# Two-layer pooling and RWKV-7 trunk: four token-half blocks in one row of slots, with merges and norms laid in as fillers

## The edit

The token blocks are regrouped into four blocks k of two token blocks each: k = 0, 1 are the halves of layer 0, k = 2, 3 those of layer 1. Each has 16 slots, and the 64 slots follow each other with no barrier or drain between them. The pooling, gates and `w_ada` columns of a block, its merge (`ma`, `mb`), output projection (`o`), norm (`n`, `b`), residual (`X`), and the next use's norm and modulation (`I`, `M`) are one list of fillers: those of block k run in the slots of block k+1 where they depend on its end, and the merge of block 3 runs behind the last slot. All activations are kept transposed (channels on partitions); the sums of squares and the spreading of the norm over partitions are small matmuls, and the PE transposes are gone. The output projection goes to DRAM (`oT`) and is read back for the residual. A weight tile serves two token blocks where it served four in layer 0, and tiles of `w_br` and `w_out` serve one. The ring of filler weights has 3 tiles in both layers (4 and 3 before), and some scan buffers now share memory. The x input, weights and output are laid out anew on the host side.

```diff
-BIGCAP = 102784
-HSZ = 32768
-
-NDW = (4, 3)
+BIGCAP = 103264
+
+NDW = 3
+NAW = 8
+NOB = 3
+NSQ = {"O": 3, "I": 2}
 NAMES = ("k", "v", "r", "z")
 WBASE = {"r": R0, "k": K0, "v": V0, "z": Z0}
 MUCOL = {"r": 0, "k": 8, "v": 16, "z": 24}
 CYCOL = {"k": 0, "v": 1, "r": 2, "z": 3}
...
+def place(s):
+
+    k, r = divmod(s, 16)
+    return k, k // 2, r // 2, 2 * (k % 2) + r % 2
+
+
+def is_full(s):
+    return s // 16 != 2
...
+MMS = {"P": 16, "h": 16, "hu": 16, "u": 16, "z": 16, "q": 2, "g": 16, "a": 16, "lo": 16, "mv": 16,
+       "ma": 8, "mb": 8, "o": 16, "n": 8, "b": 8}
+COST = {"P": 16, "h": 3, "hu": 4, "u": 16, "z": 16, "q": 2, "g": 16, "a": 4, "lo": 16, "mv": 16,
+        "ma": 8, "mb": 8, "o": 16, "n": 2, "b": 2, "X": 1, "I": 0.5, "M": 0.7}
...
+def input_stage(kb, tbl, gap, pace=1):
+
+    sq, b = norm_tail([Entry("I", kb, tbl, wt=pace * COST["I"], c=c) for c in range(16)], "I", kb, tbl, 0)
+    ms = [Entry("M", kb, tbl, wt=pace * COST["M"], c=c, of=b) for c in range(16)]
+    return [Entry("RL", kb, tbl), Entry("pad", 1 if kb == 3 else 0, tbl, wt=gap)] + sq, b, ms
+
+
+def merge_stage(k, nxt, gap, pace=1):
+
+    def m_part(tbl):
+        out = [Entry("GL", k, tbl, c=0), Entry("GL", k, tbl, c=1)]
+        for c in range(16):
+            it = Item("m", k // 2, c)
+            out += [Entry("ma", k, tbl, it, c=c), Entry("mb", k, tbl, it, c=c)]
+            if c + 2 < 16:
+                out.append(Entry("GL", k, tbl, c=c + 2))
+        return out
+
+    def o_part(tbl, mb):
+        os_ = [Entry("o", k, tbl, Item("o", k // 2, c), deps=[mb] if c == 0 else [], c=c) for c in range(16)]
+        out, b = norm_tail(os_, "O", k, tbl, 1)
+        return out, b, os_
+
+    def x_part(tbl, b, os_):
+        xs = [Entry("X", k, tbl, wt=(pace if tbl else 1) * COST["X"], c=c, of=b) for c in range(16)]
+        ls = [Entry("XL", k, tbl, c=c, of=os_[c]) for c in range(16)]
+        out = [ls[0], ls[1], Entry("pad", k, tbl, wt=gap / 2)]
+        for c in range(16):
+            out.append(xs[c])
+            if c + 2 < 16:
+                out.append(ls[c + 2])
+        return out
+
+    m0, m1 = m_part(0), m_part(1)
+    o0, b0, e0 = o_part(0, m0[-1])
+    o1, b1, e1 = o_part(1, m1[-1])
+    seq = [Entry("YL", k, 0, rel=16 * k + 17), Entry("pad", k, 0, wt=gap / 2)] + m0 + o0[:2] + [Entry("YL", k, 1, rel=16 * k + 18)] + o0[2:] + [b0]
+    seq.append(Entry("GG", k))
+    seq += mix(m1, x_part(0, b0, e0))
+    if not nxt:
+        return seq + o1 + [b1] + x_part(1, b1, e1)
+    s0, bi0, ms0 = input_stage(k + 2, 0, gap)
+    s1, bi1, ms1 = input_stage(k + 2, 1, gap, pace)
+    seq += mix(o1, s0 + [bi0] + ([Entry("GS", k + 2, a=0, b=16)] if k == 0 else []) + ms0)
+    seq += [b1] + x_part(1, b1, e1) + s1 + [bi1] + ms1
+    if k == 0:
+        seq.append(Entry("H", k + 2, 1))
+    return seq
...
+def lay_period(t, front, fillers, room, ready):
+
+    P = Period(t, NPT)
...
+    while fillers and load < room and fillers[0].rel <= t:
+        load += fillers[0].wt
+        q.append(fillers.pop(0))
+    tot = max(100.0, load + sum(e.wt for e in ps))
...
+    periods = [lay_alone(-10, pro)]
+
+    gates = gate_items(0)
+    ada0 = ada_items(0, 0, range(32, 48)) + ada_items(0, 1, range(32))
+    pl = pool_items(0)
+    sb0, bb0, mb0 = input_stage(1, 0, 60)
+    sb1, bb1, mb1 = input_stage(1, 1, 60)
+    late = sb0 + [bb0] + mb0 + sb1 + [bb1] + mb1
+    body = mix(pl + gates[:28] + mix(gates[28:], late), ada0)
+    fill = [body]
+
+    g1 = gate_items(1)
+    mg0, mg1 = merge_stage(0, True, 60), merge_stage(1, True, 60, 4)
+    fill.append(pool_items(1) + mix(mg0, g1[:42]) + g1[42:52])
+    fill.append(g1[52:] + mix(mg1, ada_items(2, 1, range(32, 48))))
+    fill.append(pool_items(3) + gate_items(3))
+    ready = {(0, 0): ms0[-1], (0, 1): ms1[-1], (1, 0): mb0[-1], (1, 1): mb1[-1]}
+    for e in mg0 + mg1:
+        if e.kind == "M":
+            ready[(e.k, e.tbl)] = e
+    lom.update(ready)
+    span = [(0, 16), (16, 32), (32, 46.4), (48, 66)]
+    for k in range(4):
+        t0, t1 = span[k]
+        fl = fill[k]
+        end = 66 if k == 3 else 16 * k + 16
...
+        ftot = sum(e.wt for v in front.values() for e in v)
+        n = t1 - t0
+        total = sum(fixed[:int(n)]) + (n - int(n)) * 60 + sum(e.wt for e in fl) + ftot
+        cum = 0.0
+        for i, t in enumerate(range(16 * k, end)):
+            cum += fixed[i]
+            room = min(i + 1, n) * total / n - cum
+            if t == end - 1:
+                room = 1e9
...
+    periods.append(lay_alone(1000, fill[3] + merge_stage(3, False, 0)))
+    return periods
...
+    m.R = [A.take([128, 16, W], BF16) for _ in range(4)]
+    m.aw = [m.R[2 + i // 4][:, (i % 4) * 4:(i % 4) * 4 + 4, :].rearrange("p a (b n) -> p (a b) n", n=128) for i in range(NAW)]
+    m.pw = [A.take([128, 16, 128], BF16) for _ in range(4)]
+    m.dw = [A.take([128, 16, 128], BF16) for _ in range(NDW)]
...
+    m.mP, m.mAK = m.mI[0], m.PA
...
+    m.f_r, m.Wi, m.sgz = m.f_k, m.sg, m.S_
...
+        elif g.kind in ("ma", "mb"):
+            w_ = kt + (8 if g.kind == "mb" else 0)
+            ins = e.matmul(bank, m.dw[g.item.slot][:, w_, :], yx(g.k)[:, w_, :], start=kt == 0, stop=last)
+        elif g.kind == "o":
+            if g.c == 0:
+                e.wait_ge(S("mrg"), mbg[(g.k, g.tbl, kt)].nm_ + 1)
+            ins = e.matmul(bank, m.dw[g.item.slot][:, kt, :], mrg(g.k)[:, kt, :], start=kt == 0, stop=last)
+        elif g.kind == "n":
+            src = g.of[kt // 4]
+            if kt % 4 == 0:
+                if g.nm == "I":
+                    e.wait_ge(S("sqI"), src.nsq + 1)
+                else:
+                    e.wait_ge(*evicted(src))
+            j = kt % 4
+            ins = e.matmul(bank[:, 2 * kt:2 * kt + 2], m.sq[g.nm][src.nsq % NSQ[g.nm]][:, j * 128:(j + 1) * 128], one2, start=True, stop=True)
+        elif g.kind == "b":
+            j, q = kt // 2, kt % 2
+            ins = e.matmul(bank[:, j * 128:(j + 1) * 128], m.hl[g.nm][:, q, 2 * j:2 * j + 1].to_broadcast([128, 128]), ident,
+                           start=q == 0, stop=q == 1)
...
+        elif g.kind == "GL":
+            for h in range(2):
+                st = ggrp[(g.k, g.tbl, g.c, h)].nst
+                e.wait_ge(S("stm%d" % (st % 2)), 16 * (st // 2 + 1))
+            if g.ngl >= 2:
+                e.wait_ge(S("mrg"), g.ngl - 1)
+            e.dma_start(out=m.gg[g.ngl % 2], in_=sg[g.tb, g.c]).then_inc(S("gl%d" % (g.ngl % 2)), 16)
+        elif g.kind == "YL":
+            for q in range(2):
+                st = max(x.nst for P in periods for x in P.order if x.kind == "q" and x.k == g.k and x.nst % 2 == q)
+                e.wait_ge(S("stm%d" % q), 16 * (st // 2 + 1))
+            n = nf(16 * g.k + 14 + g.tbl)
+            e.wait_ge(S("yst%d" % (n % 2)), 16 * ((n + 1) // 2 if n % 2 else n // 2))
+            e.wait_ge(S("yst%d" % (1 - n % 2)), 16 * ((n // 2) if n % 2 else n // 2))
+            e.wait_ge(*grouped(last_h[(g.k, 0)] if g.tbl == 0 else mbg[(g.k, 0, 15)]))
+            e.dma_start(out=yx(g.k), in_=yab[g.tb]).then_inc(S("yl"), 16)
+        elif g.kind == "o":
+            e.wait_ge(*evicted(g))
+            e.dma_start(out=oT[g.k, g.tbl, :, g.c, :], in_=m.ob[g.nob % NOB]).then_inc(S("ost%d" % (g.nob % NOB)), 16)
+        elif g.kind == "XL":
+            if g.nob >= NOB:
+                e.wait_ge(S("ost%d" % (g.nob % NOB)), 16 * (g.nob // NOB))
+            e.wait_ge(S("ost%d" % (g.of.nob % NOB)), 16 * (g.of.nob // NOB + 1))
+            if g.nxl >= 2:
+                e.wait_ge(S("xw"), 2 * (g.nxl - 1))
+            e.dma_start(out=m.ob[g.nob % NOB], in_=oT[g.k, g.tbl, :, g.c, :]).then_inc(S("xl%d" % (g.nxl % 2)), 16)
+            e.dma_start(out=m.xx[g.nxl % 2], in_=(x_in if g.k < 2 else xm)[g.tb, :, g.c, :]).then_inc(S("xl%d" % (g.nxl % 2)), 16)
+        elif g.kind == "X":
+            n = g.xl.nob
+            e.wait_ge(S("xw"), 2 * g.nx + 2)
+            dst = xm[g.tb, :, g.c, :] if g.k < 2 else y_out[g.tbl, :, g.c, :]
+            e.dma_start(out=dst, in_=m.ob[n % NOB]).then_inc(S("ost%d" % (n % NOB)), 16)
```

More of the change, by code:

```diff
@@ L21 @@
 NPR = 8
-NSI = 32
+NSLOT = 64
+NPER = 66
 NPT = 13
@@ L115, in drain @@
         return self.e.drain()
[L118 to L125, removed]
-        self.first = False
-def dense_plan():
-    gi = 0
[L133 to L213, removed]
-                gi += 1
[L215 to L265, removed]
@@ new lines, with __init__ @@
+class Item:
+    def __init__(self, kind, l, a=0, b=0):
+        self.kind, self.l, self.a, self.b = kind, l, a, b
+        self.first = self.last = None
+        self.slot = self.sem = self.count = None
+class Entry:
+    def __init__(self, kind, k, tbl=0, item=None, deps=(), wt=None, **kw):
+        self.kind, self.k, self.l, self.tbl, self.item = kind, k, k // 2, tbl, item
+        self.tb = 2 * (k % 2) + tbl
+        self.n = MMS.get(kind, 0)
+        self.wt = COST.get(kind, 0) if wt is None else wt
+        self.mw = self.wt
+        if kind == "pad":
```

(146 more changed lines are left out.)

1587 lines of the change are left out of this document (753 added, 834 removed).

## What the kernel has to compute

```python
for l in range(2):                                   # x: (4, 2048, 2048)
    mod = silu(c) @ w_ada[l] + b_ada[l]              # shift, scale, gate
    h = rmsnorm(x, g_pre[l]) * (1 + scale) + shift
    u_a, z_a, shifted, gate_a, gate_b = split(h @ w_in[l])          # 10368 columns
    y_a = grouped(causal_multiscale_pool(u_a), w_pool[l]) * pool_scale[l] * silu(z_a)
    r, k, v, z_b, w_lo, a_lo = split(token_shift(shifted, mu[l]))
    decay = exp(-exp(-softplus(-(w0[l] + tanh(w_lo) @ w_decay_up[l])) - 0.5))
    a = sigmoid(a0[l] + a_lo @ w_aaa_up[l])
    # layer 1 blends v with layer 0's v by a third small projection of h, w_mv_down and w_mv_up
    o = wkv7(r, decay, k, v, -kk, kk * a)            # 16 heads of 64, a state carried along the tokens
    y_b = (headnorm(o) * lnx_g + lnx_b + bonus) * silu(z_b)
    merged = sigmoid(gate_a) * (y_a @ w_br_a[l]) + sigmoid(gate_b) * (y_b @ w_br_b[l])
    x = x + gate * rmsnorm(merged @ w_out[l], g_post[l])
```

## The kernel as it stood

| what | value |
|---|---|
| time, median of 3 runs | 4383.89 us (4379.44 to 4458.64) |
| profiled execution, slowest core | span 4394.8 us (cores 4366.0 to 4394.8 us) |
| PE busy | 3655.1 us, 83% of the span |
| DVE, ACT, POOL busy | 2631.1, 1634.8, 218.4 us |
| granted TensorE clock, by core | 0.934 to 0.947 of full speed |
| chain that ended last | PE 56%, DVE 17%, issue 11%, ACT 8%, DMA 4% |

### Profiler output for the unedited kernel

One profiled execution on the slowest core, in us unless ns is written; L12 is line 12 of the kernel. 1 busy time (PEld: TensorE's weight loads), 2 busy tenths in 40 slices (PEclk: granted clock), 3 DMA queues, 4 the chain that ended last, 5 costly groups with the idle time before them and its releaser, 6 DMA issues.

```text
span 4394.8 us, 109345 instructions; the slowest of 8 cores (4366.0 to 4394.8 us)
## 1 busy us (share of the span) xinstructions
PE 3655.1 (83%) x45300; PEld 1806.1 (41%) x45300; DVE 2631.1 (60%) x6508; ACT 1634.8 (37%) x3302; POOL 218.4 (5%) x347
## 2 busy tenths in 40 slices
PE   1288878789999999998798978777888888888688
PEld 1134434344444444444343434333444444444233
DVE  3336676665666566663455765667766666676345
ACT  2333434344444444442001443434444444444001
POOL 2100000000000000001000000000000000000010
PEclk9889999999999999999899989889999999999899
DMA  9931212032434343336846342112222222222693
GB/s 176 132 63 34 42 24 48 20 65 56 85 63 83 70 76 71 71 67 130 182 99 156 138 129 48 32 30 47 38 47 40 47 53 40 49 48 53 128 174 134
DMA packets 238735, 339.55 MB, mean 77 GB/s; under 512 B 83456, under 2 KB 192288, under 8 KB 229792
## 3 DMA queue, kind: packets, MB, share of 16 engines
q0 software_dynamic: 137136, 170.81, 26.3%
q1 hardware_dynamic: 88624, 149.16, 10.7%
q10 hardware_dynamic: 12480, 12.58, 1.0%
HBM read 431.96 MB, written 71.32 MB: 115 GB/s over the span
## 4 chain that ended last, share of the span: by engine, by line
PE 56%; DVE 17%; issue 11%; ACT 8%; DMA 4%; POOLq 1%; POOL 1%; DVEq 1%; ACTq 0%; SPq 0%
PE pb L106 40%; PE pF L106 8%; PE pR L106 7%; DMA big<-yabT 2%; DVE big L1577 2%; ACT big L1111 2%; POOLq L513 1%; ACT big L1113 1%; DVE big L1414 1%; DVE big L1373 1%; DVE big L1418 1%; ACT big L1148 1%; DMA big<-w_in 1%; POOL big L1737 1%; ACT big L1043 1%
## 5 line engine op out<-in xcount | busy, mean ns | idle before, releaser
L106 PE MATMUL pb<-big 128*128 128x512 bf16 (+4 forms) x10608 | 2556.7, 384 | 274.8 <-DMA big<-yabT 60.4
L106 PEld LDWEIGHTS pb<-big 128*128 128x128 bf16 (+2 forms) x10608 | 938.3, 99 | 1354.1 <-issue 267.6
L106 PE MATMUL pF<-big 64*64 64x64 bf16 (+2 forms) x16104 | 606.8, 211 | 12.9 <-DVE big L1376 6.6
L106 PE MATMUL pR<-big 64*64 64x64 bf16 (+1 forms) x13080 | 491.8, 204 | 112.7 <-DVE big L1418 96.9
L106 PEld LDWEIGHTS pF<-big 64*64 64x64 bf16 (+1 forms) x16104 | 381.6, 110 | 407.0 <-issue 267.4
L106 PEld LDWEIGHTS pR<-big 64*64 64x64 bf16 (+1 forms) x13080 | 314.4, 110 | 423.3 <-DVE big L1418 186.6
L1558 DVE TENSOR_TENSOR big<-big 128x512 f32<-128x512 f32 x224 | 154.0, 691 | 312.1 <-ACT big L1120 216.2
L1148 ACT ACTIVATE big<-pb 128x512 f32<-128x512 f32 x240 | 143.9, 600 | 367.3 <-PE pb L106 367.3
L1373 DVE TENSOR_TENSOR big<-pF,big 128x512 bf16<-128x512 f32 x256 | 176.3, 689 | 166.0 <-PE pF L106 165.7
L1042 ACT ACTIVATE big<-pF 128x512 bf16<-128x512 f32 x256 | 152.7, 596 | 298.5 <-PE pF L106 297.8
L1043 ACT ACTIVATE big<-pR 128x512 bf16<-128x512 f32 x320 | 190.4, 595 | 166.0 <-PE pR L106 166.0
(11 more groups left out here) (212 smaller groups left out, 3661.0 us busy)
## 6 DMA issues: line engine op xcount, KB each, us to landing
big<-w_in POOLq DMA_DIRECT2D x162, 512.0 KB, 5.9
big<-w_ada POOLq DMA_DIRECT2D x96, 512.0 KB, 8.9
big<-x SPq DMA_DIRECT2D x32, 1024.0 KB, 8.6
sgT<-big SPq DMA_DIRECT2D x192, 128.0 KB, 2.5
big<-sgT SPq DMA_DIRECT2D x192, 128.0 KB, 6.4
big<-w_out POOLq DMA_DIRECT2D x32, 512.0 KB, 27.4
xmid<-big SPq DMA_DIRECT2D x16, 1024.0 KB, 4.9
yabT<-big SPq DMA_DIRECT2D x96, 128.0 KB, 2.2
```

Source lines behind the costliest of these rows:

```text
L106: return self._carry(self.e.matmul(out, lhsT, rhs, start=start, stop=stop))
```

## A guess before measuring

It took PE to bound layer 0's slots, transfers the input stage, and layer 1's slots to be unfilled. 4384 - 90 - 90 - 210 + 20 + 80 gave about 4090 us; it predicted 4080 us, 8 in 10 between 3940 and 4250.

## Timing with the edit

Run time went up by 11.1%.

The kernel takes 4869.23 us (median of 4, 4865.27 to 5114.75) against 4409.87 us (median of 4) for the kernel before in the same comparison. As a ratio that is 1.1111, with a 95% interval of 1.109 to 1.1133: 11% slower. In some executions the cores of one die run at a lower clock and take longer; ratios leave these out, and where a kernel had only one undisturbed execution, that one is quoted.

A forecast was written before the change was run, and what follows sets the result against it.

The forecast's parts named there:

- The matmul work hardly changes, so the idle time decides.: Whole kernel: matmul work stays nearly the same, so the change in PE's idle time sets the gain.
- The merge laid into slots gives back 90 us, and layer 1's slots 150 + 60 us less 20.: Layer 0's merge: 90 us back; layer 1's slots: 150 from idle, 60 from clock, less 20 for tighter shared buffers.
- Idle PE time in layer 1's slots can be filled.: Layer 1's slots: the merge of layer 0's second half fills 150 of their 252 us without PE work.
- The input stage ends 110 us sooner, less 20 us.: Input stage: needs half of x before slot 0, ends near 230 instead of 340 us; some 20 us for first weights.
- The last merge pays 60 to 100 us for more bytes.: Last merge: 47 MB plus about 30 MB take 435 us at 176 GB/s, partly under leftover fillers; 60 to 100 us added.
- The named way to a slower end, in-order queues that stall the walk by some 8 us in each slot, 4600 us.: DVE, ACT, SyncE queues: merge pieces and DRAM round trips cost 510 us over 64 slots; slower by over 2%: 0.06.

## Afterwards

### Why the prediction was wrong

The change was forecast to take 4080 us (3940 to 4250) and took 1.1111 times the time before, 4869.23 us. It was forecast faster by 7% and is slower by 11%.

**The main cause.** The merge was rebuilt so that it could be cut into fillers: one half at a time, transposed, with the projection and x moved through DRAM for each 128 channels. Then its pieces on DVE were put between the steps of the recurrence. With the residual, modulation and square pieces of the slots cut short and the residual's transfers left out, but every matmul, gate load and weight load in place, the ratio falls from 1.1111 to 1.0595: 226 us of the 487 us of slowdown. The short arithmetic alone gave 71 us back and the missing transfers alone 100 us. Of the rest, the last merge, rebuilt in the same form, is 121 us longer, and the slots ahead of any merge piece are 143 us longer, against 51 us saved at the start. DVE and ACT work in order: a residual piece that waits for its landing holds up the steps of the recurrence queued behind it, and those hold PE. One such row made ACT wait 45.31 us and PE 43.96 us.

The Trainium skill, "DMA: Bandwidth & Descriptors", section "Anatomy of one DMA — SWDGE (gpsimd) path", gives a transfer a fixed cost of about 2 us, mostly the confirmation that the last byte has landed. The trace agrees in direction: the read-back of 256 KB takes a median of 4.4 us from issue to landing and its store to scratch 6.6 us, and with the loads for two pieces in flight four residual pieces took 12.3 us in the longest stall (2399.06 to 2411.38 us), 3.1 us each for 1.44 us of arithmetic. The figure that the Trainium skill gives there is for transfers that GpSimd issues; these are issued by SyncE, and no run here shows the fixed part by itself.

Point by point:

- *"The matmul work hardly changes, so the idle time decides."* Right: 11552 matmuls with an output of 128x512 on both sides, 3655.1 and 3771.9 us of PE, while its idle time grew by 354 us. Of the 117 us more of work, 84 are on these same matmuls (2907.5 for 2823.8 us), at a granted clock of 0.916 to 0.921 over the cores where it was 0.934 to 0.947.
- *The merge laid into slots gives back 90 us, and layer 1's slots 150 + 60 us less 20.* This is the step that failed, the largest term of the sum. It counted the idle time of PE as room and the merge as matmuls. The matmuls did fit: by a fit over the slots they cost nothing beyond their own time. The DVE and ACT parts of the merge, and their waits, were given no price, though they come up to 16 in a row. The planner counts a residual piece as one matmul (about 0.25 us), 16 of the 64 as four, and DVE needs 1.44 us for it, or 3 us with its landing. The slots with the merges in them grew from 3717 to 4118 us in place of shrinking by 280. Of these 401 us, 258 lie behind slot 15, where the merges are, and 143 in the slots before it (994 for 851 us), which took over the norm and modulation of the next block and `w_ada` columns. Some 48 us of the 143 are 193 matmuls that the kernel before ran later. The forecast put nothing against this move; cutting the pieces short gave back 13 us there, and what holds the rest stays open.
- *Idle PE time in layer 1's slots can be filled.* Only in part. With both layer-0 merges as stages of their own the kernel takes 4993.2 us, so filling does return 124 us. But each merge with the next input then takes 473 and 468 us, against 270 us a half in the kernel before (539 us for both), some 400 us more for the two. The comparison that the forecast made, old stage against fill, left out that the filler is a costlier merge.
- *The input stage ends 110 us sooner, less 20 us.* Right in kind, 51 us measured of the 90 (slot 0's walk ends at 315 us for 366 us). Transfers still bound it: their share of the DMA engines was 0.94 up to 57 us, where the squares of the norm begin and PE's first matmul after 58.1 us of waiting, and 0.97 to 0.99 from 91 to 200 us. Between them the share was 0.00 for 34 us, while the norm was worked out.
- *The last merge pays 60 to 100 us for more bytes.* Right in kind and too small: 121 us (433 for 312). Its 77 MB at 176 GB/s, 435 us, came close to the length, but by two errors that cancel: about 83 MB moved (192 GB/s for 433 us), and faster. Taking something off for transfers under leftover fillers was the mistake in size. With half of its weight tiles, 16 MB less, it took 385 to 390 us, and without the read-back, the load of x and one of two stores 369 us, so bytes are a part of it. A part that the forecast didn't have is a serial end: the last 16 residual pieces run behind the last matmul, 52 us from it to the end of the span (4813.3 to 4865.8 us) where the kernel before had 13 us (4382.1 to 4394.8 us).
- *The named way to a slower end, in-order queues that stall the walk by some 8 us in each slot, 4600 us.* This mechanism is what the traces show, and a slower end got too small a chance (0.06). Its 510 us was too little: the slots came out 681 us longer than forecast, 401 more in place of 280 less, though not all of that is stalls of the queues. It came in clumps: a slot with 16 residual pieces took 81 us with PE busy for 26, and with these pieces cut short and their transfers left out the same slot took 39 us with PE busy for 25.

What stays open: with all cuts of the slot pieces the kernel still takes 1.0595 times the time before. Its profile is 252 us longer than that of the kernel before. The last merge is 109 of these (421 for 312); 81 have come together when slot 15's walk ends (1298 us for 1217), ahead of any merge piece; 62 come in the slots behind it. No run took the 81 and the 62 apart. Spreading the residual pieces more thinly over the slots wasn't tried on the chip.

### What to carry to other kernels

Price a filler on every engine that it touches, not only on the one whose idle time it fills: add up its vector and activation time and its waits for landings, slot by slot, and look at what is queued behind it on the in-order engines. A piece that waits for a transfer should not stand ahead of a step that the critical recurrence needs. And compare the old stage with the new form run alone before counting what the overlap hides; here the new form alone took 473 and 468 us a half where the old took 270, some 400 us more for the two, and the overlap gave back 124 us.

### What the runs showed that I had not expected

Cutting the arithmetic of the residual pieces from 750 to 235 ns moved a part of DVE's time into waiting: its wait for x rose from 83.5 to 111.8 us. Arithmetic and transfers each leave the other to set the pace when cut alone: a slot with 16 such pieces and no squares went from 81 us to 78 with the short arithmetic, to 55 without the transfers, and to 39 with both, 42 us back where the two alone gave 3 and 26. Over the whole kernel both together gave 226 us where the two alone gave 71 and 100; there the squares, cut in the joint run only, have a share in the difference.

What a stage saves can come back as a cost behind it: the start was 51 us shorter, and the 15 slots behind it, which took over a part of its work, 143 us longer, of which some 48 us are matmuls moved forward.

PE loses twice when it starves: in the slot with PE busy for 26.37 of 81 us the granted clock was 0.59, near the 1.2 GHz level, so the matmuls that did come ran slower; in the slot of 50 us with PE busy for 46.44 it was 1.00, the 2.4 GHz level. Block 2's clock of 0.85 stretches its 683 us of PE time by about 78 us (each stretch of PE work times one less its granted clock).
